# Two more expert weight loads queued ahead of the first gathers in a one-core decoder layer

**Profile.** The page is one execution under the profiler, slowest core; times in us unless marked ns, Lnnn a source line. Parts: engine busy times, 40 slices in busy tenths (PEclk is TensorE's granted clock), DMA queues, the critical chain, the costliest instruction groups (busy, mean ns, idle before and its releaser), DMA issues.

```text
span 494.2 us, 7372 instructions
## 1 busy us (share of the span) xinstructions
PE 473.5 (96%) x2366; PEld 358.1 (72%) x2366; DVE 343.2 (69%) x734; ACT 277.6 (56%) x548; POOL 95.3 (19%) x141
## 2 busy tenths in 40 slices
PE   7799999999999999999999998999999999999992
PEld 7776676767777777776787885777677777777761
DVE  3848484847575754656753667798798698699796
ACT  4624545454536366865730345486877677587633
POOL 3020000000000000010200000526645554554200
PEclk9999999999999999999999998999999999999997
DMA  8059221212121211720000669697999999973354
GB/s 296 25 182 366 64 77 40 73 47 70 51 62 62 56 69 44 292 91 1 2 0 1 255 231 379 203 321 225 422 423 423 423 384 384 365 296 151 145 221 170
DMA packets 18388, 91.34 MB, mean 185 GB/s; under 512 B 6593, under 2 KB 6721, under 8 KB 13568
## 3 DMA queue, kind: packets, MB, share of 16 engines
q1 hardware_dynamic: 13552, 83.47, 45.2%
q0 software_dynamic: 4816, 7.61, 4.4%
HBM read 89.23 MB, written 15.73 MB: 212 GB/s over the span
## 4 chain that ended last, share of the span: by engine, by line
PE 73%; DVE 10%; DMA 9%; ACT 3%; issue 3%; SPq 1%; DVEq 0%; POOL 0%; ACTq 0%
PE bank L561 24%; DMA set<-w_expert 6%; PE bank L826 4%; PE bank L587 3%; PE bank L685 3%; PE bank L833 3%; PE bank L831 3%; PE bank L832 3%; PE bank L687 3%; PE bank L686 3%; PE bank L598 3%; PE bank L608 3%; PE bank L854 2%; PE bank L858 2%; PE bank L856 2%
## 5 line engine op out<-in xcount | busy, mean ns | idle before, releaser
L982 ACT ACTIVATE attn<-attn,neg_max 128x128 f32<-128x128 f32 (+3 forms) x48 | 26.6, 558 | 53.9 <-DVE neg_max L1294 53.9
L561 PE MATMUL bank<-hT_high,w_qv_high 128*128 128x512 f32 x128 | 52.1, 407 | 1.1 <-DVE hT_low L1261 0.6
L561 PE MATMUL bank<-hT_low,w_qv_high 128*128 128x512 f32 x128 | 50.2, 392 | 0.0
L561 PE MATMUL bank<-hT_high,w_qv_low 128*128 128x512 f32 x128 | 49.9, 390 | 0.0
L1583 DVE TENSOR_TENSOR set_low<-set,gu_high 128x1024 fp32r<-128x1024 f32 x36 | 42.7, 1219 | 3.7 <-ACT gu_high L1132 3.5
L1132 ACT ACTIVATE gu_high<-set 128x1024 fp32r<-128x1024 f32 x36 | 36.6, 1055 | 7.8 <-DMA set<-w_expert 3.8
L478 POOL TENSOR_SCALAR_AFFINE_SELECT wide<-wide 128x128 f32<-128x128 f32 x8 | 4.0, 518 | 184.4 <-ACT wide L1053 184.4
L831 PE MATMUL bank<-gu_high,xT_high 128*128 128x512 f32 x96 | 38.8, 404 | 0.0
L832 PE MATMUL bank<-gu_high,xT_low 128*128 128x512 f32 x96 | 37.4, 390 | 0.0
L1294 DVE CUSTOM_DVE_ANT_0 attn<-bank,attn 128x128 f32<-128x128 f32 (+3 forms) x48 | 21.9, 488 | 16.2 <-issue 15.6
L1363 DVE SCALAR_TENSOR_TENSOR x_rows<-bank,mix_root,x_rows 128x512 f32<-128x512 f32 x24 | 17.9, 749 | 18.2 <-PE bank L687 18.0
(11 more groups left out here) (274 smaller groups left out, 1208.5 us busy)
## 6 DMA issues: line engine op xcount, KB each, us to landing
set<-w_expert SPq DMA_DIRECT2D x12, 2048.0 KB, 27.3
w_raw<-w_qkv SPq DMA_DIRECT2D x24, 512.0 KB, 3.6
set<-w_expert SPq DMA_DIRECT2D x12, 1024.0 KB, 28.3
attn<-w_expert SPq DMA_DIRECT2D x4, 2048.0 KB, 27.3
mixer_w<-w_out SPq DMA_DIRECT2D x1, 4096.0 KB, 14.5
attn<-w_expert SPq DMA_DIRECT2D x4, 1024.0 KB, 22.1
set<-y_dram SPq DMA_DIRECT2D x4, 1024.0 KB, 8.5
x_rows<-x SPq DMA_DIRECT2D x4, 512.0 KB, 5.8
```

The lines of the kernel that those rows point to most:

```text
L561: mm = pe.matmul(dst[:, :], w_split[w][of_w][:, c, :], hT[of_h][:, c, :], start=(c + k == 0), stop=(c == KC - 1 and k == 2))
L982: act.activation(prob[:, u % 4, 0:w], prob[:, u % 4, 0:w], ACT.Exp, bias=neg_max[:, u:u + 1], scale=-1.0, accum_out=den[:, u:u + 1]).then_ ...
```

**Timings so far.**

- median of 3 runs: 497.31 us (496.69 to 499.49)
- the profiled execution: 495.97 us, span of the core 494.2 us
- TensorE busy, share of the span: 96% (VectorE 69%, ScalarE 56%, GpSimd 19%)
- mean granted TensorE clock: 0.988
- DMA engines' busy share, 304 to 308 us: 1.04
- 308 to 312 us: 0.53
- 312 to 316 us: 0.62
- 316 to 320 us: 0.69
- 320 to 324 us: 1.00

**Task.**

```python
def hierarchical_moe(h, w_gr, b_gr, w_er, b_er, w_gate, w_up, w_down):
    ...
    for g in range(N_GROUPS):
        gate = jnp.einsum('bsd,edf->bsef', h, w_gate[g])
        up = jnp.einsum('bsd,edf->bsef', h, w_up[g])
        act = jax.nn.silu(gate) * up * combine[:, :, g, :, None].astype(h.dtype)
        y = y + jnp.einsum('bsef,efd->bsd', act, w_down[g]).astype(f32)
    return y.astype(h.dtype)
```

**Modification.** The wait for the third expert's gather moves down by three requests. The third expert's down weights, and the fourth's gate and up weights, are asked for before the wait; only the fourth's down weights stay behind it. The gate and up weights of the fourth still wait for `sq_summed`, which frees the memory that they fill.

```diff
@@ block.sync @@
             load_gu(2, 2)
-            sp.wait_ge(gathered[SETS - 2], 16)
             load_down(2, 2)
             sp.wait_ge(sq_summed, len(MIX_GROUPS))
             load_gu(3, 3)
+            sp.wait_ge(gathered[SETS - 2], 16)
             load_down(3, 3)
```

**Predicted.** The prediction took TensorE to bound the kernel where the change acts. It summed 497.31 us + 3.0 (wait for the first gather) - 0.5 (gate-weight wait gone) = 499.8 us, range 496.8 to 502.6.

**Effect.** Change in run time: +1.5%.

The kernel after takes 503.21 us (501.83 to 505.93, 4 runs) against 497.0 us (494.86 to 499.49, 4 runs): the ratio is 1.015, 95% interval 1.0106 to 1.0194. It is slower by 1.5% (6.2 us), two and a half times the 2.5 us that were forecast, and outside the range. The profiled execution has a span of 501.1 us against 494.2.

The account below looks back on a forecast made before the run.

Parts of the forecast that it names:

- Which transfer would be hit, and the direction: Start of the expert stage: the first gather lands late and TensorE waits for it; slower by over 0.5% given 0.50.
- the second gather would just fit: Gather after the first: it has 7 us before its use, so it should land in time.
- The wait, forecast as 3.0 us more: TensorE before the transposes: the first gather, sharing with weights, lands near 315.5 to 317.6 us, adding about 3.0 us.
- the prediction's own bounds for the landing: First gather's landing: near 315.5 to 317.6 us, against 314.3 us before the change.
- Its own worse case: First gather: if gathers share worse with weights, the wait grows to 5 us and the time to 502 us.
- The gain, forecast as 0.5 us: At 349.10 us: TensorE's 0.47 us wait for gate weights goes, with the weight queue ahead, saving 0.5 us.
- The strongest way to the other side: First gather: engines serve its short packets between weight packets almost without delay; cost under 0.5 us, time 497.0 us.

**Why the prediction was wrong.**

**The main cause.** The change makes the kernel 1.5% slower because the first gather of token rows runs against 3 MB of expert weights queued ahead of it, and TensorE has nothing else to do meanwhile. The gather takes 10.3 us from issue to landing instead of 4.4, TensorE idles 6.26 us instead of 0.37, and then works 1.8 us longer on its way to the next expert because its clock has fallen (0.52 in 320 to 324 us). Everything behind is moved by that, to a span of 501.1 instead of 494.2 us. With only 1 MB of weights moved ahead the gather took 5.3 us and the kernel was not measurably slower (ratio 1.0022, 0.9987 to 1.0057).

**Which transfer would be hit, and the direction: right.** The prediction named the first gather, TensorE's wait for it, and a slower kernel. It also said that the second gather would just fit; TensorE did not wait for it (it landed at 320.9 us, and even in the kernel before its transposes began only at 321.42).

**The wait, forecast as 3.0 us more: half of the 5.9 us measured.** This is the term that failed. The prediction let the gather's data flow from 311.5 us, and took 512 KB to need up to 6.1 us, the time between the landings of two later gathers that had met weights. The 6.1 us came out: from the first gather packet (314.1 us) to the landing (320.0 us) it was 5.9. The start was wrong: even in the kernel before nothing moved until 311.8 us, and in the kernel after nothing until 314.1. The DMA queues of each profiled run, from the start of the gather's issue to the last tenth of a microsecond without a gather packet, and over the next tenth (q0 is the gathers' queue, q1 the weights'):

| kernel | stretch without a packet on q0, us | packets and MB on q1 in it | next 0.1 us | packets on q0 in it | us from issue to first packet |
|---|---|---|---|---|---|
| before | 309.93 to 311.8 | 14, 0.10 | 311.8 to 311.9 | 6 | 1.9 |
| 1 MB ahead | 309.59 to 311.5 | 99, 0.75 | 311.5 to 311.6 | 1 | 1.9 to 2.0 |
| after (3 MB ahead) | 309.67 to 314.1 | 184, 1.90 | 314.1 to 314.2 | 3 | 4.4 to 4.5 |
| 4 MB ahead | 308.50 to 312.9 | 196, 1.79 | 312.9 to 313.0 | 3 | 4.4 to 4.5 |
| 3 MB ahead, 2 MB of it in 4 KB pieces | 308.49 to 312.8 | 350, 1.74 | 312.8 to 312.9 | 1 | 4.3 to 4.4 |
| 3 MB ahead, TensorE kept busy | 310.03 to 314.4 | 190, 1.87 | 314.4 to 314.5 | 1 | 4.4 to 4.5 |

So about 2.5 us were lost in these four kernels before anything of the gather moved, with 4 KB pieces as without. The rest is small: the 3.0 us stood 0.3 below the upper of the prediction's own bounds for the landing (1.2 to 3.3 us after 314.3). Its own worse case, a wait of 5 us and a time of 502 us, came nearest, but the wait grew by 5.9 us and the clock came on top.

**Why a contended gather is slow.** In 314 to 316 us of the kernel after, the two queues moved nearly as many packets as each other, 43 of weights (0.70 MB) and 41 of gathers (0.17 MB): 16 KB to each of the weights' and 4 KB to each of the gathers'. With the fourth expert's gate and up weights in 4 KB pieces it was 133 (0.52 MB) and 123 (0.32 MB); the gather then took 8.0 us, and the kernel 500.13 us (ratio 1.0088, an interval that overlaps the change's). With 4 MB ahead instead of 3 the gather still landed at 319.6 us, 4.3 us before the weights were all in, so it does not wait for the queue to empty. The fifth of the bytes holds for the start only: up to the landing at 320.0 us the gathers' queue moved 1.14 MB, over twice the first gather's 512 KB (with 4 MB ahead 0.57 MB), and the second gather landed 0.9 us after the first. So rows of a later gather had moved while part of the first was still to come, and its landing was set by its slowest part and not by the queue's mean rate. Which part that is, the profile does not show. The equal counts were measured with 3 MB ahead in 314 to 316 us (43 and 41, 133 and 123) and with 4 MB ahead from the first gather packet to the landing (188 and 184). They do not hold throughout: in 316 to 318 us of the kernel after it was 30 of weights and 145 of gathers. By which rule the engines choose was not shown.

**The clock, not in the sum: 1.8 us.** The prediction took the wait at its own length and put nothing for what comes behind it. In the idle stretch of 6.26 us the granted clock fell, from 1.00 in 316 to 317 us to 0.50 in 317 to 323.8; it was 0.52 in 320 to 324 us, and the eight transposes took 1.97 us instead of 1.09. With seven unused matmuls in the gap the clock stayed at 1.00 and the stretch from the transposes to the next expert took 5.08 us instead of 6.84, as long as in the kernel before (5.07). With 1 MB ahead, after 1.25 us of idling, the clock had not fallen (transposes 1.09 us); with 4 KB pieces, after 3.98 us, it had (transposes 1.97 us, a clock of 0.57 in 316 to 320 us). For the whole time the gain from the unused matmuls is not shown: 502.06 us, 1.15 under the change and within the noise. In the kernel after the clock was back at 1.00 in 324 to 328 us, with matmuls running since 320.04.

**The gain, forecast as 0.5 us: right.** The wait of 0.47 us for the fifth expert's gate weights went, and the step into it took 9.69 instead of 10.32 us: 0.6 us back. Nothing more came: from there to the end of the span the kernel after stays 6.8 to 6.9 us behind. In sum: -0.3 for an earlier end of the routing in that execution (the first expert's matmuls begin at 311.89 instead of 312.16 us), 5.9 for the wait, 1.8 for the clock, -0.6 back, which makes 6.8 of the 6.9 us between the spans.

**The strongest way to the other side** (short packets slipping between those of the weights with almost no delay) had it right that the gather's packets move among those of the weights (41 beside 43 in 314 to 316 us), and the cost wrong: the first of them moved 4.4 us after the issue began, and beside as many packets of four times the size (16 KB to 4 KB) the gather had a fifth of the bytes, 0.17 of 0.87 MB.

What stays open is why no gather packet moves for 4.3 to 4.5 us. In the last 2.4 to 2.5 us before the first one, 1.06 MB of weights in 83 packets moved in the kernel after (311.6 to 314.1 us), 1.08 MB in 122 with 4 MB ahead (310.4 to 312.9), 1.05 MB in 85 with TensorE kept busy (311.9 to 314.4) and 0.97 MB in 238 with 4 KB pieces (310.4 to 312.8), so it is not a number of packets. With 1 MB ahead only 0.15 MB of weights was left when the first gather packet moved (311.5 to 317 us). No run here shows the cause.

**What to carry to other kernels.**

A wait in front of a prefetch may leave the DMA engines partly idle (0.53 to 0.69 busy here) and still be what keeps the path clear for a small transfer that the compute engine is about to need. Ask what is issued into the gap and who waits for it, and let only so much go ahead as has nearly drained when the small transfer's data start to move (here 1 MB more cost nothing measurable, 3 MB cost 1.5%). When a gather of small rows must share with bulk loads, look at the ratio of packet sizes: cutting rows of 16 KB to 4 KB brought the gather from 10.3 to 8.0 us here. And price a new TensorE wait of some us with the slow matmuls behind it (1.8 us more behind a wait of 6.26 us here; behind one of 1.25 us the transposes kept their 1.09 us).

**What the hardware showed that was not expected.**

- A gather issued behind a full weight queue moved its first packet 4.3 to 4.5 us after its issue began, in four kernels alike, against 1.9 to 2.0 us where at most 0.15 MB of weights was still to move by then.
- The kernel before ranged from 492.92 to 500.02 us over 19 runs on one chip, and mostly went with the mean granted clock of the run: 0.996 at 492.92, 493.16 and 494.12 us, 0.983 and 0.984 at 500.02 and 499.57 us, though 0.992 at 498.05 us. A difference of 1 us needs many runs here, or the timeline of a stretch.
